# A hybrid decoder step: final norm by sums over rows with folded weights, and two steps reordered ahead of gate and up

### What is the reference?

```python
hn = _rms_norm(x, norm_ffn[l])
gate, up = jnp.split(hn @ w_gate_up[l], 2, axis=-1)
x = x + (jax.nn.silu(gate) * up) @ w_down[l]
...
y = _rms_norm(x, norm_final)     # x * rsqrt(mean(x*x) + eps) * g, per token
```

### Which lines change?

At the start of gate and up the low part of the last row is made ahead of the sum `s2` on VectorE, and ScalarE makes the high part of the third weight (`part(IN_TURNS, 0, 2, False)`) ahead of the high part of `s2`.

In the tail, the last 344 tokens no longer have their squares summed after the turning. ScalarE squares each row as it is finished, VectorE adds rows 1 to 6 to the sum, and TensorE adds over the partitions with a column of ones, row 7 apart. The three last tiles are turned by a plain float32 product with a diagonal matrix of the norm's weights in place of a transpose: rows 0 to 6 ahead of the last unit, row 7 behind it. Tiles 5 and 7 are scaled by ScalarE, tile 6 and the samples by VectorE, with no weights left to multiply.

```diff
--- before.py
+++ after.py
@@ -79,6 +79,8 @@
 EARLY_PIECE = PIECE
 EARLY = 2 * EARLY_PIECE
 EARLY_TILES = EARLY // P
+REST = TOKENS - EARLY_TILES * P
+REST_SUMS = 400
 
 HALF, QUAD, KH = TOKENS // 2, TOKENS // 4, KT // 2
 PAIRS_FF = D_FF // (2 * P)
@@ -534,6 +536,12 @@
         gain_loaded = sem("gain_loaded")
         y_turned = sem("y_turned")
         y_ready = sem("y_ready")
+        y_scaled = sem("y_scaled")
+        rest_square = sem("rest_square")
+        rest_acc = sem("rest_acc")
+        rest_total = sem("rest_total")
+        rest_root = sem("rest_root")
+        rest_factor = sem("rest_factor")
         y_stored = [sem(f"y_stored{i}") for i in range(3)]
 
         w_in, w_ret, w_att, w_out, w_gu, w_down = (
@@ -592,6 +600,15 @@
 
         def last_sums():
             return h_out[:, 0, first], h_out[:, 0, second], h_out[:, 1, first], h_out[:, 1, second]
+
+        tail_space = temp[:].rearrange("p a b -> p (a b)")
+        diag_gain = tail_space[:, 0:D].rearrange("p (k c) -> p k c", k=KT)
+        rest_sum = tail_space[:, D:D + REST]
+        rest_sq = tail_space[:, D + REST:D + 2 * REST]
+        rest_rows = slice(EARLY_TILES * P, TOKENS)
+        rest_ps = unit_ps[0][:, 2, REST_SUMS:REST_SUMS + 4]
+        root_of, factor_of = gains[:, 1, 0:4], gains[:, 1, 4:8]
+        sample_ps = (unit_ps[1][0:SAMPLES, 2, :], unit_ps[0][0:SAMPLES, 2, :])
 
         def last_row():
 
@@ -879,13 +896,17 @@
 
             sp.wait_ge(unit_done, U_LAST)
             sp.dma_start(gain_row[:], a["norm_final"].partition_broadcast(P)).then_inc(gain_loaded, 16)
-            for t in range(CHUNKS + 1):
-
-                sp.wait_ge(y_ready, t + 1)
-                if t < CHUNKS:
-                    sp.dma_start(out["y_prompt"][0, t * P:(t + 1) * P, :], y_row[:, t % 3, :]).then_inc(y_stored[t % 3], 16)
+            for t in range(CHUNKS):
+
+                if t < EARLY_TILES:
+                    sp.wait_ge(y_ready, t + 1)
+                elif t == EARLY_TILES + 1:
+                    sp.wait_ge(y_ready, EARLY_TILES + 1)
                 else:
-                    sp.dma_start(out["y_sample"][:, 0, :], y_row[0:SAMPLES, t % 3, :]).then_inc(y_stored[t % 3], 16)
+                    sp.wait_ge(y_scaled, 1 + (t - EARLY_TILES) // 2)
+                sp.dma_start(out["y_prompt"][0, t * P:(t + 1) * P, :], y_row[:, t % 3, :]).then_inc(y_stored[t % 3], 16)
+            sp.wait_ge(y_ready, EARLY_TILES + 2)
+            sp.dma_start(out["y_sample"][:, 0, :], y_square[0:SAMPLES, :]).then_inc(y_stored[CHUNKS % 3], 16)
 
             for g in range(3):
                 sp.wait_ge(y_stored[g], 16 * 3)
@@ -1507,6 +1528,11 @@
                     mm = pe.transpose(y_ps[t % 3][0:n, k // 4, (k % 4) * P:(k % 4 + 1) * P], wide[:, k, t * P:t * P + n], ident)
                 mm.then_inc(y_turned, 1)
 
+            def turn_rest(t, k):
+
+                return pe.matmul(y_ps[t % 3][:, k // 4, (k % 4) * P:(k % 4 + 1) * P], wide[:, k, t * P:(t + 1) * P],
+                                 diag_gain[:, k, :], start=True, stop=True)
+
             for m in range(KT):
                 last_unit(Place(U_LAST), m, (0, 1), (h_ready, sum(FF_CHUNKS[:LAST])))
             for m in range(KT):
@@ -1516,10 +1542,33 @@
                         for g in range(2):
                             pe.wait_ge(unit_free[g], U_REST // 2)
                     turn_rows(m)
-            for g in range(2):
-                pe.wait_ge(unit_free[g], U_FINAL // 2)
-            for t in range(EARLY_TILES, CHUNKS + 1):
-                turn_rows(t)
+                if m == KT - 2:
+                    pe.wait_ge(diag_ready, 2)
+                    pe.wait_ge(unit_free[1], Place(U_REST).half(m - 1) + 1)
+                    for t in range(EARLY_TILES, CHUNKS):
+                        pe.wait_ge(y_ready, t - 2)
+                        for k in range(m):
+                            turn_rest(t, k)
+                    pe.wait_ge(unit_free[0], Place(U_REST).half(m) + 1)
+                    for t in range(EARLY_TILES, CHUNKS):
+                        turn_rest(t, m)
+
+            pe.wait_ge(unit_free[1], U_FINAL // 2)
+            for t in range(EARLY_TILES, CHUNKS):
+                turn_rest(t, KT - 1).then_inc(y_turned, 1)
+            pe.wait_ge(rest_acc, KT - 2)
+            pe.wait_ge(rest_square, KT)
+            for i in range(4):
+                n = P if i < 3 else SAMPLES
+                c = slice(i * P, i * P + n)
+                pe.matmul(rest_ps[0:n, i:i + 1], rest_sum[:, c], const("ones")[:, 0:1], start=True, stop=False)
+                mm = pe.matmul(rest_ps[0:n, i:i + 1], rest_sq[:, c], const("ones")[:, 0:1], start=False, stop=True)
+            mm.then_inc(rest_total, 1)
+            pe.wait_ge(rest_root, 2)
+            for k in range(KT):
+                mm = pe.matmul(sample_ps[k // 4][:, (k % 4) * P:(k % 4 + 1) * P], wide[:, k, SEQ:TOKENS], diag_gain[:, k, :],
+                               start=True, stop=True)
+            mm.then_inc(y_turned, 1)
 
 
         @block.scalar
@@ -2026,10 +2075,10 @@
                     sums_high(m // 2)
 
             row_high(KT - 1)
+            part(IN_TURNS, 0, 2, False)
             act.wait_ge(s_raw, KH)
             s2, s4, s1, s3 = last_sums()
             act.activation(s2_hi[:, KH - 1, :], s2, ACT.Copy).then_inc(s_high, 1)
-            part(IN_TURNS, 0, 2, False)
             snapshot(IN_TURNS, 0, 0)
             act.activation(a_hi[:, KH - 1, second], s1, ACT.Copy).then_inc(s_high, 1)
             part(IN_TURNS, 0, 3, False)
@@ -2100,17 +2149,34 @@
                 for k in range(nf):
                     row_part(c, k)
 
-            for t in range(CHUNKS + 1):
-                n, g = P if t < CHUNKS else SAMPLES, t % 3
+            def tile_square(t):
+
+                g = t % 3
                 act.wait_ge(y_turned, t + 1)
-                if t:
-
-                    act.wait_ge(act_step, 2 * t)
-                act.activation(y_square[0:n, :].rearrange("p (a b) -> p a b", a=2), y_ps[g][0:n], ACT.Square,
-                               accum_out=fin[0:n, g, 0:1]).then_inc(act_step, 1)
+                wait(act, act_step, 2 * t)
+                act.activation(y_square[:].rearrange("p (a b) -> p a b", a=2), y_ps[g], ACT.Square,
+                               accum_out=fin[:, g, 0:1]).then_inc(act_step, 1)
                 act.wait_ge(act_step, 2 * t + 1)
-                act.activation(fin[0:n, g, 0:1], fin[0:n, g, 0:1], ACT.Sqrt, scale=1.0 / D, bias=const("eps", n)[:, 0:1])\
+                act.activation(fin[:, g, 0:1], fin[:, g, 0:1], ACT.Sqrt, scale=1.0 / D, bias=const("eps")[:, 0:1])\
                    .then_inc(act_step, 1)
+
+            for m in range(KT):
+                act.wait_ge(unit_free[m % 2], Place(U_REST).half(m) + 1)
+                act.activation(rest_sq if m else rest_sum, wide[:, m, rest_rows], ACT.Square).then_inc(rest_square, 1)
+                if m < EARLY_TILES:
+                    tile_square(m)
+
+            act.wait_ge(rest_total, 1)
+            for n, c in ((P, slice(0, 3)), (SAMPLES, slice(3, 4))):
+                act.activation(root_of[0:n, c], rest_ps[0:n, c], ACT.Sqrt, scale=1.0 / D, bias=const("eps", n)[:, 0:1])\
+                   .then_inc(rest_root, 1)
+            act.wait_ge(rest_factor, 2)
+            for i in (0, 2):
+                t = EARLY_TILES + i
+                act.wait_ge(y_turned, t + 1)
+                act.wait_ge(y_stored[t % 3], 16 * (t // 3))
+                act.activation(y_row[:, t % 3, :].rearrange("p (a b) -> p a b", a=2), y_ps[t % 3], ACT.Copy,
+                               scale=factor_of[:, i:i + 1]).then_inc(y_scaled, 1)
 
 
         @block.vector
@@ -2720,8 +2786,8 @@
             s2, s4, s1, s3 = last_sums()
             step(dve.tensor_tensor(s1, a21, a22, ALU.add))
             step.settle()
+            row_part_low(m)
             dve.tensor_tensor(s2, s1, a11, ALU.subtract).then_inc(s_raw, 1)
-            row_part_low(m)
             step(dve.tensor_tensor(s3, a11, a21, ALU.subtract))
             dve.wait_ge(s_raw, k + 1)
             dve.wait_ge(a_ready, A_FF + m)
@@ -2813,25 +2879,43 @@
 
             def y_out(t):
 
-                n, g = P if t < CHUNKS else SAMPLES, t % 3
+                g = t % 3
                 dve.wait_ge(act_step, 2 * t + 2)
                 wait(dve, y_stored[g], 16 * (t // 3))
-                step(dve.reciprocal(fin[0:n, g, 1:2], fin[0:n, g, 0:1]))
+                step(dve.reciprocal(fin[:, g, 1:2], fin[:, g, 0:1]))
                 step.settle()
-                ps = y_ps[g][0:n]
-                dve.scalar_tensor_tensor(out=y_row[0:n, g, :].rearrange("p (a b) -> p a b", a=2), in0=ps,
-                                         scalar=fin[0:n, g, 1:2], in1=gain_row[0:n, :].rearrange("p (a b) -> p a b", a=2),
+                dve.scalar_tensor_tensor(out=y_row[:, g, :].rearrange("p (a b) -> p a b", a=2), in0=y_ps[g],
```

(24 more changed lines are left out.)

### Where does the old version spend its time?

How to read it: one execution, slowest core, us unless ns; L and a number is a source line. 1 busy time by engine, 2 the same in 40 slices (tenths; PEclk the granted TensorE clock), 3 DMA queues, 4 the chain that set the end, 5 groups by cost and what they waited for, 6 DMA issues and landing times.

```text
span 1761.0 us, 29821 instructions
## 1 busy us (share of the span) xinstructions
PE 1740.2 (99%) x12458; PEld 1704.2 (97%) x12458; DVE 838.3 (48%) x928; ACT 517.9 (29%) x942; POOL 948.7 (54%) x520
## 2 busy tenths in 40 slices
PE   7999999999999999999999999999999999999998
PEld 7999999999999999999989999999999999999998
DVE  5733322455555154546837787444544444533213
ACT  6533321012010244556102234333333333101003
POOL 3788873323323422223437449987888886355550
PEclk9999999999999999999999999999999999999999
DMA  7333324123133525265724431222222223723212
GB/s 247 120 121 99 122 94 156 34 78 112 52 96 99 174 64 168 89 211 166 194 84 133 144 132 51 93 97 72 78 89 72 72 72 105 267 69 125 63 56 97
DMA packets 165118, 196.51 MB, mean 112 GB/s; under 512 B 7305, under 2 KB 139649, under 8 KB 165033
## 3 DMA queue, kind: packets, MB, share of 16 engines
q1 hardware_dynamic: 137168, 152.72, 26.8%
q10 hardware_dynamic: 27865, 42.56, 7.2%
HBM read 137.27 MB, written 57.99 MB: 111 GB/s over the span
## 4 chain that ended last, share of the span: by engine, by line
PE 93%; DVE 3%; DMA 1%; ACT 1%; issue 0%; SPq 0%; POOL 0%; DVEq 0%; POOLq 0%; ACTq 0%
PE unit_ps L1050 42%; PE pair_ps L1112 36%; PE unit_ps L1498 4%; PE task_banks L1332 2%; PE task_banks L1305 1%; PE task_banks L1318 1%; PE task_banks L1229 1%; PE task_banks L1213 1%; PE task_banks L1206 1%; PE task_banks L1215 1%; DMA x_row<-in_x_prompt 1%; DVE s_lo L2177 0%; PE task_banks L1201 0%; PE task_banks L1186 0%; PE task_banks L1237 0%
## 5 line engine op out<-in xcount | busy, mean ns | idle before, releaser
L1050 PE MATMUL unit_ps<-a_hi,w_part 128*128 128x344 f32 x2592 | 523.3, 327 | 2.0 <-ACT a_hi L1573 1.6
L912 POOL TENSOR_TENSOR w_part<-w_raw,consts 128x1024 fp32r<-128x1024 f32 (+1 forms) x69 | 164.4, 2383 | 588.7 <-PE unit_ps L1050 530.7
L1050 PEld LDWEIGHTS unit_ps<-a_hi,w_part 128*128 128x128 f32 x2592 | 422.1, 188 | 10.9 <-issue 8.0
L1050 PE MATMUL unit_ps<-a_lo,w_part 128*128 128x344 f32 x1296 | 275.3, 321 | 0.7 <-DVE a_lo L2163 0.7
L1112 PE MATMUL pair_ps<-a_hi,slots_a 128*128 128x258 f32 x1536 | 258.1, 283 | 1.6 <-DVE a_lo L2177 1.3
L1050 PEld LDWEIGHTS unit_ps<-a_lo,w_part 128*128 128x128 f32 x1296 | 218.8, 189 | 1.0 <-DVE a_lo L2163 1.0
L1112 PEld LDWEIGHTS pair_ps<-a_hi,slots_a 128*128 128x128 f32 x1536 | 216.1, 190 | 2.1 <-DVE a_lo L2177 1.5
L915 POOL TENSOR_TENSOR w_part<-w_raw,w_part 128x1024 fp32r<-128x1024 f32 (+1 forms) x71 | 193.6, 2726 | 15.0 <-DVE a_lo L2163 9.7
L1602 ACT ACTIVATE snap<-pair_ps 128x516 f32<-128x516 f32 x128 | 77.0, 601 | 216.7 <-PE pair_ps L1112 216.7
L1112 PE MATMUL pair_ps<-a_lo,slots_b 128*128 128x258 f32 x768 | 139.7, 284 | 0.0
L2186 DVE TENSOR_TENSOR h_out<-pair_ps,snap 128x516 f32<-128x516 f32 x64 | 44.4, 694 | 198.7 <-ACT snap L1602 128.4
(11 more groups left out here) (290 smaller groups left out, 3013.3 us busy)
## 6 DMA issues: line engine op xcount, KB each, us to landing
w_raw<-in_w_in SPq DMA_DIRECT2D x38, 512.0 KB, 3.9
h_spill<-h_out SPq DMA_DIRECT2D x11, 1032.0 KB, 5.0
raw_a<-in_w_gate_up SPq DMA_DIRECT2D x11, 1024.0 KB, 6.8
raw_b<-in_w_gate_up SPq DMA_DIRECT2D x11, 1024.0 KB, 5.1
gate_spill<-stage ACTq DMA_DIRECT2D x16, 516.0 KB, 2.8
a_lo<-h_spill SPq DMA_DIRECT2D x15, 516.0 KB, 5.3
w_raw<-in_w_down SPq DMA_DIRECT2D x16, 448.0 KB, 3.6
att_in<-att_spill ACTq DMA_DIRECT2D x3, 2048.0 KB, 7.9
```

The costliest lines, as they stand in the source:

```text
L912: pool.tensor_tensor(part[:, 0], raw, one, ALU.mult).then_inc(w_high, 1)
L1050: mm = pe.matmul(unit_ps[s][:, n, 0:PIECE], w_part[:, slot, w, k0 + by * k, :], x[:, k, n * PIECE:(n + 1) * PIECE], start=(k == 0 and part ...
```

### What were the times without the change?

| what | value |
|---|---|
| time, median of 3 runs | 1762.29 us (1762.21 to 1763.51) |
| profiled execution: time, span | 1762.81 us, 1761.0 us |
| TensorE busy | 1740.2 us, 99% of the span |
| VectorE, ScalarE, GpSimd busy | 48%, 29%, 54% |
| mean granted clock of TensorE | 0.997 of full |
| last store issued, end of the span | 1758.75 us, 1761.0 us |
| 512 KB store of a tile, issue to landing | 2.6 us (median) |

### What was predicted before the run?

TensorE was taken to bound both places. A gain of 2.0 us at gate and up and a loss of 3.5 us in the tail summed to +1.5 us, so 1763.8 us, range 1760.8 to 1766.2.

### Did it help?

New time over old: 1.0026, so close to no change.

The changed kernel takes 1767.29 us (median of 9 runs, 1766.77 to 1768.68) beside 1762.51 us for the kernel before: 4.78 us longer, ratio 1.0026 with an interval of 1.0018 to 1.0035. The forecast was 1763.8 us, with a range up to 1766.2.

What follows compares the result with a forecast made beforehand.

Steps and rivals of the forecast that it cites:

- a loss of 3.5 us in the tail: Tail: 21 float32 products ahead of the last unit and the work behind it end at about 1764.5 against 1761.0.
- Gate and up would save 2.0 us: Start of gate and up: first gap shrinks about 0.6 us, second of 0.80 closes, clock may return 1.6; 2.0 counted.
- All of it would be kept, as TensorE is busy behind it: Behind the start of gate and up: the whole 2.0 us saved reaches the end, since TensorE is busy there.
- The clock would stay up: Gate and up, 3.2 us behind the gaps: granted clock no longer 0.50, so 1.6 us more come back.
- The products delay the last unit by 5.5 us: Tail: 21 float32 diagonal products, two records of 0.13 us each, 0.26 a product, make the last add 5.5 us later.
- Behind the last add the tail needs about 9 us in place of 11: Tail from 1755.5: turnings 0.8, sums 1.3, roots 1.0, scaling 2.1, stores 3.8 us, ending at 1764.5.

### Why was the prediction wrong?

The forecast of 1.5 us more was a loss of 3.5 us in the tail and a gain of 2.0 us at the start of gate and up. The loss came, 3.80 us with the new tail alone; the gain did not, and with the two reorderings alone the kernel took 1.05 us more.

The main cause of the measured 4.78 us: 21 float32 products with the diagonal were put on TensorE in front of the last unit, where the trace shows no idle TensorE. They take 4.61 us. With them left out the kernel came 3.97 us sooner than the changed one, and with transposes in their place 2.44 us sooner. Behind the last unit, where the change was to pay for this, the trace shows 11.0 us in place of 11.56.

- *Gate and up would save 2.0 us.* This step failed. The first half of it was right: the wait for the last row's low part fell from 1.33 to 0.62 us. The forecast then closed the second gap because GpSimd's low part comes early. It looked at one releaser alone. With the weight ready, the next condition decided, ScalarE's copy of the first product's bank: in ScalarE's order it stands behind the high part of `s2`, which had just been moved back on VectorE. The gap became 1.86 us, in all six profiles of the new order; it is 0.80 in both of the old. The growth is as long as the subtraction for `s2` itself grew, from 0.70 to 1.78 us; at 0.70 the gap would have stayed near 0.8 us, an estimate (1.86 less 1.08). With the two reorderings alone the kernel took 1.05 us more than before (interval from 0.35 less to 3.0 more): a gain of 2.0 is excluded, a loss is not shown. Whether the copy, set ahead of the high part of `s2`, would close the gap was not tried.
- *All of it would be kept, as TensorE is busy behind it.* This failed as well. In the changed kernel's profile, where the clock stayed up, the fifth product began 14.68 us behind the last output unit's end in place of 15.86, so 1.2 us ahead, but at the second pair of the products that sum the norm's squares 0.3 us of it were left (31.11 us in place of 31.41). The chain of work shows both ends, in the kernel before and in the changed one:

```profile
1043.36 1.44 DVE temp L2669 x4
...
1074.77 0.87 PE pair_ps L1077 x4
```

```profile
1043.39 1.44 DVE temp L2735 x4
...
1074.50 0.87 PE pair_ps L1098 x4
```

The last row's sums run through VectorE, ScalarE and GpSimd in order, and this chain was permuted, not shortened: `s4` was ready at 1054.95 after the change and at 1054.13 before. Further on, TensorE is not always busy either: at the start of the down projection it waited for low parts from VectorE, 0.4 us in one wait before and 0.8 us in two after, so in this profile the 0.3 us were given back there.

- *The clock would stay up.* It did in one profile of six. From the last output unit's end to the second pair of the norm's sums the old order took 31.41 and 31.45 us in two profiles, both with a stretch at 0.50 of the clock. The new order took 31.11 with none, 31.64 and 31.91 with one as long as before, 32.48, 33.07 and 33.12 with one about twice as long. Beside a stretch of the same length the new order is 0.2 to 0.5 us slower.
- *The products delay the last unit by 5.5 us.* The mechanism was right and the size too large: 0.22 us each, not 0.26, so 4.61 us. The forecast took 0.13 us for each of a product's two records, the busy time of 16 such records in the kernel before (2.1 us) divided by 16. That time counts the end of a group, under which the next matmul has already begun; from start to start, 12 of those records take 1.25 us (37.49 to 38.74), 0.10 each:

```profile
37.49 1.50 PE L1098 MATMUL task_banks<-diag,consts 128*128 128x128 f32 x12
38.74 0.74 PE L1050 MATMUL unit_ps<-a_hi,w_part 128*128 128x344 f32 x3
```

The Trainium skill, in "FP8 and Floating Point Precision" under TensorE Precision Notes, says that true float32 takes four passes through the array; an estimate by it, 4 x 128 columns at 2.4 GHz, is 0.21 us, and this trace agrees with 0.22, beside 0.11 for a transpose of the same size.
- *Behind the last add the tail needs about 9 us in place of 11.* This is the term of the tail that was mis-sized most: it needs 10.4 us (1755.06 to 1765.5). Turning, sums, roots and scaling are as counted (5.2 us together, to 1760.29); the sums over partitions, an estimate that no row of the trace before gave, took 1.4 us. From there to the end it is 5.2 us, not 3.8, a size that no row gave either. The three stores leave within 1.6 us, the first 4.8 us behind the last unit; the DMA engines move nothing for the first 0.7 us, are 99% busy at 404 GB/s until about 1764, and the end follows about 1.5 us later. The gain of one root for all tiles is spent in this queue: having the sample tokens' products done 1.7 us sooner moved the measured time by 0.1 us, and leaving out two of the three stores as well moved it by 2.3 us.

The forecast's tail was 3.5 us slower and the tail alone measured 3.80, but that is luck: 0.9 us too much in front of the last unit and 1.4 too little behind it nearly cancel. What carried the time out of the range is the 2.0 us that gate and up did not give. Not shown is why some executions of the new order had no low clock there and others twice as much as before; that was not tried.

### What carries over to other kernels?

As with the 4.61 us here, work that is moved out of a tail into a stretch where the matrix engine never idles costs its full time there, and it pays only if the tail behind it shrinks by more: compare from the last unit's end to the end of the last store, not engine by engine. A serial tail that makes all outputs ready at once gives its gain to the store queue; a tail that hands out tiles one after another hides the stores. When a wait ends, ask for the second-latest condition, and look for it in every in-order engine whose order the change touches.

### What did the runs show of the hardware?

VectorE's subtraction for `s2`, 128x516 with both operands in SBUF, takes 0.70 us in the kernel before, where GpSimd is idle, and 1.78 us in the changed one, where the weight's low part on GpSimd had begun 0.94 us ahead of it. An operation that VectorE had begun first kept its time: the low part of the last row takes 1.23 us in the changed kernel, where GpSimd begins 0.22 us behind it, as in the kernel before, where GpSimd is idle:

```profile
1048.89 1.23 DVE L2177 TENSOR_TENSOR a_lo<-wide,a_hi 128x1032 fp32r<-128x1032 f32 x1
```

The Trainium skill, in "SBUF — State Buffer" under Who interferes with whom, says that only the port pair shared by VectorE and GpSimd contends and that it is an exclusive lock; the trace agrees in that VectorE's operation grew by 1.08 us beside a GpSimd one of 2.16 us.

The same order of the same work got a granted clock of 1.00 behind a gap of 1.86 us in one execution, and 0.50 and 0.56 over 6.5 us in another. One profile of a clock step isn't enough to book it as a gain.
